# Rounded pair sums for the squares of the neighbourhood heads in a two-block transformer kernel

## The chip, the cores and the metric

One Trainium2 chip, one core. The metric is device microseconds of one execution; before and after are each given as the median of three runs. TensorE (PE) does the matrix products, VectorE (DVE) and ScalarE (ACT) the elementwise work, SyncE (SP) and GpSimd (POOL) issue the transfers.

## The reference, cut to what matters

The reference runs two blocks one after the other on 256 latent and 256 context rows of width 1024, each block with two layers, all in float32. In each layer of the first block one projection of the normalized rows gives, among others, the queries and keys of the neighbourhood attention, 8 heads of 64 features each, and each head's vector is divided by its root mean square:

```python
na = p[..., OFF_NA:].reshape(b_, s_, 3, NA_HEADS, NA_DIM)
nq = rms_norm(na[:, :, 0], g_nq)
nk = rms_norm(na[:, :, 1], g_nk)
# rms_norm: xf * rsqrt(mean(xf * xf, axis=-1) + EPS) * g
```

The change touches only how the sums of squares of nq and nk are formed. Context queries (nq of the 256 context rows) are needed in layer 0 alone, so nq has 512 columns there and 256 in layer 1; nk has 512 in both.

## The kernel before, in words

Everything is kept with features on the 128 partitions and rows (512 of them, context first) along the columns. A weight product in full accuracy is done by `split_product` (L607): weights and activations are each held as a rounded part (type float32r) and a remainder, and three rounded products (L608 to L610) sum into a PSUM bank. ScalarE makes the rounded part of a weight chunk of 128 x 1024 by a copy (`small_hi`, L1529), VectorE the remainder by a subtraction (`small_lo`, L2104). Both run ahead of TensorE by up to three chunks (`split_weights(..., 3)`), and SP loads a chunk into one of six slots once the last user of that slot is done.

nq and nk are four tiles of 128 features each (two heads per tile). The order of the work is written out by hand, one program per engine, and each engine runs its program strictly in order, with waits on the signals of the others. For each of the two names, the loop runs over i = 0 to 4:

- TensorE (`project_heads`, L856): the product of tile i (8 x 3 rounded products), then the square sum of tile i - 1 (`head_sum`, L682, which calls `sum_squares`, L647). The sum is a plain float32 product (L655) of the squares with `pair`, a 128 x 128 matrix of ones in its two 64 x 64 blocks on the diagonal, so that it comes out on all 64 partitions of its head.
- ScalarE (`projected_heads`, L1633): for nk a rounding copy of a cq tile (L1631); the split of a weight chunk ahead; the square of tile i (L1423) into one of four buffers; then for tile i - 1 `rms` (L1405), which is Ln (L1409) and Exp (L1411) on the sum, 1/rms.
- VectorE (`projected_heads`, L2346): the remainder of a weight chunk ahead (L2104); the copy of tile i out of PSUM (L2029); for nk the remainder of a cq tile (L2343); the scaling of tile i - 1 by 1/rms and the gain (`scale_head`, L2333, at L2044); in layer 0, at i = 1 and i = 3, a row block (L2146), two passes over 1024 columns that compute a part of the modulation.

In layer 1 the copy of nq is done by ScalarE behind the square (L1619), and VectorE scales the six cq tiles within nq's loop at i = 1 (`behind`, `scale_cq`). Layer 1 has no row blocks. In nq of layer 1 the sum of the last tile comes behind the next product (ckv, 512 columns); in the other three cases it follows the loop's last product with nothing in between.

The functions in the order TensorE, ScalarE, VectorE:

Of the kernel before, what the change touches and what calls it, by code (L numbers as in the profile page):

```python
# [34 lines left out]
F32 = mybir.dt.float32  # L35
ALU = mybir.AluOpType
ACT = mybir.ActivationFunctionType
AXX = mybir.AxisListType.X

P = 128  # L40
D, L, T, TC = 1024, 2, 256, 256
KT = D // P
TT = T + TC
QL, KVL, NH, NOPE, ROPE, VD = 768, 256, 8, 64, 32, 64
QK = NOPE + ROPE
ND = 64
# [206 lines left out]
def columns(sizes):  # L253

    at, out = 0, {}
    for name, n in sizes:
        out[name] = (at, at + n)
        at += n
    return out, at
# [3 lines left out]
    ("c", 16), ("b_ada", 96), ("g_attn", 16), ("g_mlp", 16), ("g_qa", 12), ("g_kva", 4),  # L263
    ("g_mla_q", 2), ("g_mla_qr", 2), ("g_mla_k", 2), ("g_na_q", 2), ("g_na_k", 2),
    ("pre", 16), ("post", 16), ("mem", 16), ("dt_bias", 16), ("a_log", 16)])
CONST, NCONST = columns([("ident", P), ("ones", P), ("pair", P), ("rot", P), ("half", 2), ("eps", 1), ("one", 1),
                         ("cos", T), ("sin", T)])
CONST2, NCONST2 = columns([("gt", P), ("le", 2 * P), ("ge", P), ("causal", W2), ("strict", W2),
                           ("neg", W2), ("decay", 4 * W2), ("cos", T), ("sin", T), ("conv_w", 64), ("conv_b", 16), ("ssd", 8), ("d_skip", 8)])
# [2 lines left out]
def program(nc, dram, numbers):  # L272
# [3 lines left out]
    with ctx:  # L276
        def sb(name, shape):
            return ctx.enter_context(nc.sbuf_tensor(name, shape, F32))
# [17 lines left out]
        def event(name, *key):  # L296

            assert not numbers or (name, *key) in numbers, (name, *key)
            return sem(name), numbers.get((name, *key), 1)
# [20 lines left out]
        def given(ring_name, key):  # L320
            return rings[ring_name][numbers.get(("slot", ring_name, key), 0)]

        def bank(key):
            return given("bank", key)

# [9 lines left out]
        assert nc.sbuf_base == wide_at + 4 * (16384 + 2 * HALF)  # L335
        x_at = -(-nc.sbuf_base // 32) * 32
        x = sb("x", [P, KT, TT])
        sq_all = sb("sq", [P, 4, TT])
        rs_at = -(-nc.sbuf_base // 32) * 32
        rs_all = sb("rs", [P, 3, TT])  # L340
        cq_last_at = -(-nc.sbuf_base // 32) * 32
# [2 lines left out]
        tmp_at = -(-nc.sbuf_base // 32) * 32  # L344
        tmp_all = sb("tmp", [P, 4, TT])
        par = sb("par", [P, NPARAMS])
        con = sb("con", [P, NCONST])
        mod_ctx = sb("mod_ctx", [P, L, 48])
        amp = sb("amp", [P, 2, KT, 2])
# [21 lines left out]
        def part(name, shape, at):  # L371
            return nc.alloc_sbuf_tensor_at(name, shape, F32R, offset=at)
# [3 lines left out]
        cq_hi = [cq_tmp[:, i, :] for i in range(4)] + [part("cq_hi4", [P, TT], prob_at + 4 * AHEAD * TT)[:, :],  # L376
                                                       part("cq_hi5", [P, TT], cq_last_at)[:, :]]
        cq_lo = part("cq_lo", [P, 6, TT], lowrank_at)
        h_parts = part("h_parts", [P, 2, KT, TT], wide_at)
        h_hi2 = [h_parts[:, 0, :, :], part("h_hi2", [P, KT, TT], wide_at - 4 * HALF)[:, :, :]]  # L380
        h_hi1 = part("h_hi1", [P, KT, TT], yT_at)
# [54 lines left out]
        def c(name):  # L436
            return con[:, CONST[name][0]:CONST[name][1]]

        ident, ones, pair, eps, one = c("ident"), c("ones"), c("pair"), c("eps"), c("one")
        cq = lowrank[:, 0:3072].rearrange("p (k t) -> p k t", k=6)  # L440
        ckv = lowrank[:, 3072:4096].rearrange("p (k t) -> p k t", k=2)
        bias = lowrank[:, :].rearrange("p (q h k) -> p q h k", q=2, h=NH)
# [3 lines left out]
        nq = wide[:, 8192:10240].rearrange("p (h t) -> p h t", h=4)  # L446
        nk = wide[:, 10240:12288].rearrange("p (h t) -> p h t", h=4)
# [128 lines left out]
        def _(pe):  # L576
# [104 lines left out]

            def head_sum(name, i, l, w, among=None):  # L682

                if name in ("nq", "nk"):
                    return sum_squares((name, i), l, 1, w, pair)
                ps = next_bank("ss", (name, i), l, until=("rs_log", (name, i), l), among=among)
                s = given("sq", ((name, i), l, 0))
                pe.wait_ge(*event("squared", (name, i), l, 0))
                mm = pe.matmul(ps[0:QK, 0:w], ones[0:QK, 0:QK], s[0:QK, 0:w], start=True, stop=True)
                full(mm, "ss", (name, i), l)  # L690
# [134 lines left out]
                turn_modulation(0, 1)  # L825

            pe.wait_ge(*event("con_in"))


            for l in range(L):  # L830
# [239 lines left out]
            for lw in range(L):  # L1070
                l = L + lw
# [332 lines left out]
        def _(act):  # L1404
# [132 lines left out]
            for l in range(L):  # L1537
# [74 lines left out]
                def projected(name, i, n, c0):  # L1612

                    split_weights((name, l, i), 3)
                    key = ((name, i), l, 0, 1) if n == 1 else (name, l, i, n)
                    if l and name in ("cq", "nq"):
                        act.wait_ge(*event("psum_full", name, l, i))
                        square(*key, bank((name, l, i))[:, 0:TT - c0])
                        act.activation(heads1[name][:, i, c0:TT], bank((name, l, i))[:, 0:TT - c0],  # L1619
                                       ACT.Copy).then_inc(*signal("copied1", name, l, i))  # L1620
                    else:
                        act.wait_ge(*event("copied", name, l, i))
                        square(*key, heads1[name][:, i, c0:TT])

                def head_rms(name, i, c0):
                    rms((name, i), l, ND, P, TT - c0, ("normed", (name, i), l, 0))
# [391 lines left out]
        def _(dve):  # L2018
# [98 lines left out]
            then(dve.reciprocal(silc[:, 0, :], silc[:, 1, :]))  # L2117
            dve.tensor_tensor(silc[:, 2, :], silc[:, 0, :], p("c"), ALU.mult).then_inc(*signal("silu_c"))
            dve.wait_ge(*event("con_in"))
            dve.wait_ge(*event("silu_c"))  # L2120
            for m in range(16):
                ins = dve.tensor_scalar(c_diag[:, P * m:P * m + P], ident, silc[:, 2, 2 * (m % KT) + m // KT:2 * (m % KT) + m // KT + 1],
# [74 lines left out]
            for l in range(L):  # L2197
# [135 lines left out]
                def scale_head(name, i, c0):  # L2333

                    gain = gq[:, 2 + l:3 + l] if name == "nq" else p("g_na_k", l)
                    dve.wait_ge(*event("squared", (name, i), l, 0))
                    dve.wait_ge(*event(copied_by(name, l), name, l, i))
                    scale_norm((name, i), l, 0, heads1[name][:, i, c0:TT], gain, slice(0, P), TT - c0, ((name, i), l))

                def low_cq(k):  # L2340

                    dve.wait_ge(*event("cq_hi", l, k))
                    dve.tensor_tensor(cq_lo[:, k, t0:TT], cq[:, k, t0:TT], cq_hi[k][:, t0:TT].bitcast(F32),  # L2343
                                      ALU.subtract).then_inc(*signal("cq_lo", l, k))

                def projected_heads(name, c0, behind=None):  # L2346

                    for i in range(5):
                        if i < 4:
                            projected(name, i, c0)  # L2350
                        if name == "nk":
                            low_cq(i)
                        if i and not (behind and i == 4):
                            scale_head(name, i - 1, c0)
                        if i == 1 and behind:
                            behind()
                        if i in (1, 3):
                            row_blocks(1)
# [666 lines left out]
def constants():  # L3025

    i = np.arange(P)
    con = np.zeros((P, NCONST), np.float32)
    put = lambda arr, table, name, v, r=slice(0, P): arr.__setitem__((r, slice(*table[name])), v)
    put(con, CONST, "ident", np.eye(P))  # L3030
    put(con, CONST, "ones", 1.0)
    put(con, CONST, "pair", (i[:, None] // 64 == i[None, :] // 64))
    rot = np.zeros((ROPE, ROPE))
    for b in (0, 16):
        for m in range(8):
            rot[b + m + 8, b + m] = -1.0
            rot[b + m, b + m + 8] = 1.0
    put(con, CONST, "rot", np.kron(np.eye(P // ROPE), rot))
    put(con, CONST, "half", (i[:, None] % 64 // ROPE == np.arange(2)[None, :]))
    put(con, CONST, "eps", EPS)  # L3040
    put(con, CONST, "one", 1.0)
    t = np.arange(T)
    inv = (10000.0 ** (-np.arange(8, dtype=np.float32) / 8)).astype(np.float32)
    row = (t // GRID).astype(np.float32)[None, :] * inv[:, None]
    col = (t % GRID).astype(np.float32)[None, :] * inv[:, None]
    ang = np.concatenate([row, row, col, col])
    put(con, CONST, "cos", np.tile(np.cos(ang), (P // ROPE, 1)))
    put(con, CONST, "sin", np.tile(np.sin(ang), (P // ROPE, 1)))

    con2 = np.zeros((P, NCONST2), np.float32)  # L3050
    causal_pair = lambda f: np.concatenate([f(i[:, None], t[None, :]), f(i[:, None] + P, t[None, P:])], axis=1)
    put(con2, CONST2, "gt", i[:, None] > i[None, :])
    put(con2, CONST2, "le", i[:, None] <= t[None, :])
    put(con2, CONST2, "ge", i[:, None] >= i[None, :])
    put(con2, CONST2, "causal", causal_pair(lambda s, l: s <= l))
    put(con2, CONST2, "strict", causal_pair(lambda s, l: s < l))
    put(con2, CONST2, "neg", causal_pair(lambda s, l: np.where(s < l, 0.0, NEG)))
    log_g = np.log(1.0 - 2.0 ** (-5.0 - np.arange(4)))
    put(con2, CONST2, "decay", np.concatenate([
        causal_pair(lambda s, l: np.where(s <= l, np.exp((l - s) * g), 0.0) * P ** -0.5) for g in log_g], axis=1))  # L3060
    inv = (10000.0 ** (-np.arange(0, P, 2, dtype=np.float32) / P)).astype(np.float32)
    ang = t.astype(np.float32)[None, :] * inv[:, None]
    put(con2, CONST2, "cos", np.concatenate([np.cos(ang), np.cos(ang)]))
    put(con2, CONST2, "sin", np.concatenate([np.sin(ang), -np.sin(ang)]))
    return {"con": con, "con2": con2}
# [20 lines left out]
```

## Time and profile before

| | us |
|---|---|
| median of 3 runs (lowest to highest) | 1908.26 (1906.8 to 1908.39) |
| the profiled execution's own time | 1908.13 |
| its span, first to last instruction | 1906.0 |
| TensorE busy (share of the span) | 1850.8 (97%) |
| VectorE busy | 1354.4 (71%) |
| ScalarE busy | 927.8 (49%) |

Busy times are sums over the span; matrix products are pipelined, so the busy time of TensorE does not say that it runs at its peak. Times inside the execution are counted from the span's first instruction. The heads in question stand at about 99 to 152 us (layer 0) and, in layer 1, at 876 to 893 (nq) and 905 to 932 us (nk).

### The profile page before, as it was taken

Reading aid. Unit: us, or ns where it says so; the run is one execution under the profiler, and the core shown is the slowest. Engines: PE = TensorE matmul, PEld = TensorE weight load, DVE = VectorE, ACT = ScalarE, POOL = GpSimd, SP = SyncE. Lnnn points to the kernel's source line nnn. Section 1 sums busy time; section 2 is a strip of 40 time slices with the busy share of each in tenths; the row PEclk is TensorE's granted clock in tenths of the full one; section 3 lists DMA queues with packets and bytes.
Section 4 is the critical chain, followed back from the end, with each engine's and each line's share of the span. In section 5 each row is a group of like instructions: output and inputs, shape, how many; then the busy total and the mean of one; then the engine's idle time right before and its main releaser. Section 6 shows DMA issues by size and latency. Waiting matters only on the chain.

```text
span 1906.0 us, 29162 instructions
## 1 busy us (share of the span) xinstructions
PE 1850.8 (97%) x11226; PEld 1563.7 (82%) x11226; DVE 1354.4 (71%) x2488; ACT 927.8 (49%) x1695; POOL 28.4 (1%) x57
## 2 busy tenths in 40 slices
PE   7999999999999999999999999999999999999998
PEld 3777656688888888888776899999999889999886
DVE  6665776688898888866477776666777665776674
ACT  3345565554432232335556665545454554554563
POOL 0000000000000000000000000000000000000000
PEclk9999999999999999999999999999999999999999
DMA  7332211254364545414232355555455325454323
GB/s 300 108 122 74 113 41 47 97 177 156 110 232 179 212 183 192 184 67 131 70 118 95 113 183 209 178 180 187 156 166 155 111 98 168 158 165 155 122 89 122
DMA packets 55575, 272.72 MB, mean 143 GB/s; under 512 B 6416, under 2 KB 6544, under 8 KB 38288
## 3 DMA queue, kind: packets, MB, share of 16 engines
q1 hardware_dynamic: 47808, 225.40, 34.3%
q0 software_dynamic: 7632, 45.47, 6.8%
q8 instruction: 91, 1.49, 0.3%
q14 instruction: 44, 0.36, 0.1%
HBM read 269.79 MB, written 1.05 MB: 142 GB/s over the span
## 4 chain that ended last, share of the span: by engine, by line
PE 83%; DVE 9%; ACT 4%; issue 2%; DMA 1%; SPq 0%; ACTq 0%; DVEq 0%
PE bank L608 20%; PE bank L610 19%; PE bank L609 19%; PE bank L957 3%; DVE small_lo L2104 2%; PE bank L644 2%; PE bank L965 2%; PE bank L760 2%; PE bank L1061 1%; PE bank L655 1%; ACT small_hi L1529 1%; DVE wide L2707 1%; DVE w_parts L2091 1%; PE bank L707 1%; PE bank L705 1%
## 5 line engine op out<-in xcount | busy, mean ns | idle before, releaser
L608 PE MATMUL bank<-h_hi,small_hi 128*128 128x256 f32 (+3 forms) x992 | 310.2, 313 | 6.2 <-DVE h_lo L2228 2.6
L610 PE MATMUL bank<-h_hi,small_lo 128*128 128x256 f32 (+3 forms) x992 | 300.4, 303 | 0.0
L609 PE MATMUL bank<-h_lo,small_hi 128*128 128x256 f32 (+3 forms) x992 | 299.3, 302 | 0.0
L2104 DVE TENSOR_TENSOR small_lo<-ring,small_hi 128x1024 fp32r<-128x1024 f32 (+1 forms) x192 | 226.6, 1192 | 101.6 <-ACT small_hi L1529 100.8
L1514 ACT ACTIVATE w_parts<-ring 128x1024 fp32r<-128x1024 f32 x192 | 201.2, 1051 | 163.5 <-PE bank L610 163.5
L609 PE MATMUL bank<-h_parts,w_parts 128*128 128x256 f32 (+1 forms) x784 | 260.7, 332 | 0.0
L2091 DVE TENSOR_TENSOR w_parts<-ring,w_parts 128x1024 fp32r<-128x1024 f32 x192 | 232.8, 1216 | 20.9 <-ACT w_parts L1514 20.9
L609 PE MATMUL bank<-b_parts,w_parts 128*128 128x256 f32 (+1 forms) x656 | 217.1, 331 | 0.0
L1529 ACT ACTIVATE small_hi<-ring 128x1024 fp32r<-128x1024 f32 (+1 forms) x192 | 193.3, 1026 | 29.2 <-PE bank L1278 15.9
L608 PEld LDWEIGHTS bank<-h_hi,small_hi 128*128 128x128 f32 (+2 forms) x992 | 185.8, 187 | 19.5 <-issue 7.8
L609 PEld LDWEIGHTS bank<-h_lo,small_hi 128*128 128x128 f32 (+2 forms) x992 | 184.7, 186 | 10.9 <-issue 2.2
L610 PEld LDWEIGHTS bank<-h_hi,small_lo 128*128 128x128 f32 (+2 forms) x992 | 184.7, 186 | 9.6
L608 PE MATMUL bank<-h_hi,w_parts 128*128 128x256 f32 (+1 forms) x512 | 164.0, 320 | 2.7 <-DVE h_parts L2622 2.7
L609 PEld LDWEIGHTS bank<-h_parts,w_parts 128*128 128x128 f32 x784 | 148.8, 190 | 13.3
L610 PE MATMUL bank<-h_hi,w_parts 128*128 128x256 f32 (+1 forms) x512 | 158.9, 310 | 0.0
L609 PEld LDWEIGHTS bank<-b_parts,w_parts 128*128 128x128 f32 x656 | 124.1, 189 | 12.0
L608 PE MATMUL bank<-b_parts,w_parts 128*128 128x512 f32 (+1 forms) x336 | 127.6, 380 | 0.0
L610 PE MATMUL bank<-b_parts,w_parts 128*128 128x512 f32 (+1 forms) x336 | 127.3, 379 | 0.0
L2146 DVE SCALAR_TENSOR_TENSOR prob<-lowrank,c_rows 128x1024 f32<-128x1024 f32 x96 | 113.4, 1219 | 0.0
L608 PEld LDWEIGHTS bank<-h_hi,w_parts 128*128 128x128 f32 x512 | 97.6, 191 | 17.0 <-issue 12.7
L608 PE MATMUL bank<-h_parts,w_parts 128*128 128x512 f32 (+1 forms) x272 | 103.6, 381 | 2.1 <-DVE h_parts L2591 2.1
L610 PE MATMUL bank<-h_parts,w_parts 128*128 128x512 f32 (+1 forms) x272 | 102.3, 376 | 0.0
(325 smaller groups left out, 3877.5 us busy)
## 6 DMA issues: line engine op xcount, KB each, us to landing
ring<-in_w SPq DMA_DIRECT2D x204, 512.0 KB, 3.5
ring<-in_w SPq DMA_DIRECT2D x96, 1024.0 KB, 4.8
lowrank<-in_rows POOLq DMA_DIRECT2D x24, 1024.0 KB, 5.1
prob<-in_rows POOLq DMA_DIRECT2D x24, 512.0 KB, 3.8
wide<-in_ada SPq DMA_DIRECT2D x8, 1024.0 KB, 9.9
ring<-in_w SPq DMA_DIRECT2D x14, 384.0 KB, 3.2
lowrank<-in_bias POOLq DMA_DIRECT2D x2, 2048.0 KB, 10.9
x<-in_x SPq DMA_DIRECT2D x2, 1024.0 KB, 9.9
```

Of the source, the lines that this page charges most:

```text
L608: pe.matmul(ps, w[0][:, k, :], hi, start=k == 0, stop=False)
L609: pe.matmul(ps, w[0][:, k, :], lo, start=False, stop=False)
L610: return pe.matmul(ps, w[1][:, k, :], hi, start=False, stop=k == nk - 1)
L644: mm = pe.matmul(out, w[:, k, :], src(k), start=first and k == 0, stop=last and k == nk - 1)
L760: mm = pe.transpose(ps[:, P * k:P * k + P], given("prob", (g, u))[:, P * k:P * k + P], ident)
L957: return pe.matmul(ps[:, 0:P * nk], qs[r, a, q:q + P], ks[r, a, 0:P * nk], start=True, stop=True)
L965: mm = pe.matmul(ps[VD * a:VD * a + VD, 0:T], vs[:, k, v:v + VD], turned[:, a, k, :], start=k == 0, stop=k == nk - 1)
L1514: act.activation(w_parts[pair][:, 0, cols], ring[:, slot, cols], ACT.Copy).then_inc(*signal("w_hi", i, a))
L1529: act.activation(small_hi[:, pair, 0:size], small[:, slot, 0:size], ACT.Copy).then_inc(*signal("w_hi", i))
L2091: dve.tensor_tensor(w_parts[pair][:, 1, cols], ring[:, slot, cols], w_parts[pair][:, 0, cols].bitcast(F32), ALU.subtract).then_inc(*signal ...
L2104: dve.tensor_tensor(small_lo[:, slot, 0:size], small[:, slot, 0:size], small_hi[:, pair, 0:size].bitcast(F32), ALU.subtract).then_inc(*sig ...
L2146: ins = dve.scalar_tensor_tensor((product1 if l else product if b < 40 else product2)[:, s, :], w, 1.0, c_rows[:, s, :], ALU.mult, ALU.mul ...
```

## The change

13 of the 16 tiles (nq and nk of two layers) are summed in two parts: i < 3 in all four loops, and i = 3 of nq in layer 1. ScalarE makes a rounded copy of the square into a second buffer of the ring of four, VectorE subtracts it from the square in place, and TensorE sums both parts by two products with a rounded `pair`. `pair` is no longer a part of the table of constants that is loaded at the start; VectorE builds it there out of `ones`, and the plain sums that are left read the same matrix.

```diff
-CONST, NCONST = columns([("ident", P), ("ones", P), ("pair", P), ("rot", P), ("half", 2), ("eps", 1), ("one", 1),
+CONST, NCONST = columns([("ident", P), ("ones", P), ("rot", P), ("half", 2), ("eps", 1), ("one", 1),
                          ("cos", T), ("sin", T)])
...
+        def square_part(key):
+            return sq_r[:, numbers.get(("slot", "sq", key), 0), :]
+
+        def two_sums(name, i, l):
+
+            return name in ("nq", "nk") and (i < 3 or (name == "nq" and l == 1))
...
         par = sb("par", [P, NPARAMS])
+        pair_at = -(-nc.sbuf_base // 32) * 32
+        sb("pair", [P, P])
         con = sb("con", [P, NCONST])
...
+        sq_r = part("sq_r", [P, 4, TT], sq_at)
+        pair_r = part("pair_r", [P, P], pair_at)
...
-        ident, ones, pair, eps, one = c("ident"), c("ones"), c("pair"), c("eps"), c("one")
+        ident, ones, eps, one = c("ident"), c("ones"), c("eps"), c("one")
+        pair = pair_r[:, :].bitcast(F32)
...
             def head_sum(name, i, l, w, among=None):
 
+                if two_sums(name, i, l):
+                    ps = next_bank("ss", (name, i), l, until=("rs_log", (name, i), l), among=among)
+                    pe.wait_ge(*event("square_hi", (name, i), l))
+                    pe.matmul(ps[:, 0:w], pair_r[:, :], square_part(((name, i), l, 1))[:, 0:w], start=True, stop=False)
+                    pe.wait_ge(*event("square_lo", (name, i), l))
+                    mm = pe.matmul(ps[:, 0:w], pair_r[:, :], square_part(((name, i), l, 0))[:, 0:w], start=False, stop=True)
+                    return full(mm, "ss", (name, i), l)
                 if name in ("nq", "nk"):
                     return sum_squares((name, i), l, 1, w, pair)
...
             pe.wait_ge(*event("con_in"))
+            pe.wait_ge(*event("pair_r"))
...
                         act.wait_ge(*event("copied", name, l, i))
                         square(*key, heads1[name][:, i, c0:TT])
+                    if two_sums(name, i, l):
+                        take(act, "sq", ((name, i), l, 1), ("psum_full", "ss", (name, i), l))
+                        act.wait_ge(*event("squared", (name, i), l, 0))
+                        act.activation(square_part(((name, i), l, 1))[:, 0:TT - c0], given("sq", ((name, i), l, 0))[:, 0:TT - c0],
+                                       ACT.Copy).then_inc(*signal("square_hi", (name, i), l))
...
             dve.wait_ge(*event("con_in"))
+            for a in range(2):
+                for b in range(2):
+                    rows, cols = slice(ND * a, ND * a + ND), slice(ND * b, ND * b + ND)
+                    ins = dve.tensor_scalar(pair_r[rows, cols], ones[rows, cols], float(a == b), None, ALU.mult)
+            ins.then_inc(*signal("pair_r"))
             dve.wait_ge(*event("silu_c"))
...
+                def low_square(name, i, w):
+
+                    dve.wait_ge(*event("square_hi", (name, i), l))
+                    dve.tensor_tensor(square_part(((name, i), l, 0))[:, 0:w], given("sq", ((name, i), l, 0))[:, 0:w],
+                                      square_part(((name, i), l, 1))[:, 0:w].bitcast(F32),
+                                      ALU.subtract).then_inc(*signal("square_lo", (name, i), l))
...
                         if i and not (behind and i == 4):
                             scale_head(name, i - 1, c0)
+                        if two_sums(name, i, l) and i < 4:
+                            low_square(name, i, TT - c0)
                         if i == 1 and behind:
                             behind()
                         if i in (1, 3):
...
-    put(con, CONST, "pair", (i[:, None] // 64 == i[None, :] // 64))
```

## Rows read from the trace of the kernel before

**Rows 1.** The page's part 4: the chain that ended last, shares of the span by engine.

```profile
PE 83%; DVE 9%; ACT 4%; issue 2%; DMA 1%; SPq 0%; ACTq 0%; DVEq 0%
```

**Rows 2.** Table of waits, TensorE, whole span: us in total, times, longest us.

```profile
PE bank L608 <- DVE h_parts L2622: 2.7, 1, 2.7
...
PE bank L655 <- ACT sq L1423: 2.0, 3, 0.7
```

**Rows 3.** The chain in order of time, heads of layer 0: start us, us, what.

```profile
109.55 0.23 PE bank L608
...
110.24 0.86 PE bank L655 x2
...
116.60 0.86 PE bank L655 x2
...
123.01 0.70 DVE wide L2029
...
124.51 1.10 PE bank L655 x2
...
150.87 1.10 PE bank L655 x2
```

**Rows 4.** The chain in order of time, products of 256 columns late in layer 1.

```profile
982.58 0.12 PE bank L610
982.69 0.43 PE bank L919 x2
```

**Rows 5.** The page's part 5: weight loads (PEld): busy, mean ns, idle before.

```profile
L609 PEld LDWEIGHTS bank<-h_lo,small_hi 128*128 128x128 f32 (+2 forms) x992 | 184.7, 186 | 10.9 <-issue 2.2
```

**Rows 6.** Timeline of ScalarE: start us, us, instruction, idle before it in brackets.

```profile
111.00 0.63 ACT L1423 ACTIVATE sq<-wide 128x512 f32<-128x512 f32 x1 [2.77 <-DVE wide L2029]
111.54 0.67 ACT L1409 ACTIVATE rs<-bank,con 128x512 f32<-128x512 f32 x1
112.24 0.63 ACT L1411 ACTIVATE rs<-rs 128x512 f32<-128x512 f32 x1
...
132.40 0.62 ACT L1631 ACTIVATE cq_hi<-lowrank 128x512 fp32r<-128x512 f32 x1
...
907.26 0.40 ACT L1631 ACTIVATE cq_hi<-lowrank 128x256 fp32r<-128x256 f32 x1
```

**Rows 7.** Timeline of VectorE, heads of layer 0.

```profile
110.27 0.69 DVE L2029 COPY wide<-bank 128x512 f32<-128x512 f32 x1 [0.79 <-PE bank L610]
113.00 0.75 DVE L2044 SCALAR_TENSOR_TENSOR wide<-wide,gq,rs 128x512 f32<-128x512 f32 x1 [2.04 <-ACT rs L1411]
...
115.96 1.22 DVE L2104 TENSOR_TENSOR small_lo<-ring,small_hi 128x1024 fp32r<-128x1024 f32 x1
117.10 0.68 DVE L2029 COPY wide<-bank 128x512 f32<-128x512 f32 x1
...
136.63 0.69 DVE L2029 COPY wide<-bank 128x512 f32<-128x512 f32 x1 [1.41 <-PE bank L610]
137.24 0.68 DVE L2343 TENSOR_TENSOR cq_lo<-lowrank,cq_hi 128x512 fp32r<-128x512 f32 x1
```

**Rows 8.** Timelines of VectorE and TensorE, heads of layer 1.

```profile
881.73 0.48 DVE L2044 SCALAR_TENSOR_TENSOR wide<-wide,gq,rs 128x256 f32<-128x256 f32 x1 [0.98 <-ACT rs L1411]
882.13 2.46 DVE L2044 SCALAR_TENSOR_TENSOR lowrank<-lowrank,par,rs 128x256 f32<-128x256 f32 x6
...
886.54 0.59 PE L655 MATMUL bank<-sq,con 128*128 128x256 f32 x2
...
923.31 0.69 DVE L2029 COPY wide<-bank 128x512 f32<-128x512 f32 x1 [1.26 <-PE bank L610]
```

**Rows 9.** The chain in order of time, start of the execution.

```profile
13.27 9.92 DMA x<-in_x
```

**Rows 10.** Stretches behind h_parts' wait: engines' busy us, then granted clock, DMA share, GB/s.

```profile
1152.00:1154.00 2.00, 1.51 (x11) 1.54 (x12) 2.00 (x6) 1.17 (x3) 0.00 (x0) 0.89 0.99 404
1154.00:1156.00 2.00, 2.00 (x11) 2.00 (x11) 2.00 (x6) 1.15 (x4) 0.00 (x0) 0.50 0.91 388
...
1158.00:1160.00 2.00, 2.00 (x19) 2.00 (x18) 1.53 (x2) 0.20 (x1) 0.00 (x0) 1.00 0.00 0
```

More of the change, by code:

```diff
@@ L337, in program @@
         x = sb("x", [P, KT, TT])
+        sq_at = -(-nc.sbuf_base // 32) * 32
         sq_all = sb("sq", [P, 4, TT])
+        assert nc.sbuf_base == sq_at + 4 * 4 * TT
         rs_at = -(-nc.sbuf_base // 32) * 32
```

## The prediction

> **What bounds the kernel now.** I read the chain of waits first, because it says which engine sets the end. TensorE holds 83% of it [rows 1]: the end moves with TensorE's time, or with whatever keeps TensorE waiting. The next question is where TensorE waits in the part that the diff touches. In the table of TensorE's waits the square sums (L655) have three waits for ScalarE's squares, 2.0 us in all, 0.7 the longest [rows 2]. The chain shows where: in layer 0 each of the two projections (nq, then nk) ends with a sum for which no product is left as cover. At 123.01 VectorE copies the last nq tile, ScalarE squares it, the sum starts at 124.51; nk's starts at 150.87 in the same way [rows 3]. From copy to sum that is 1.50 us.
>
> The other rows price one sum. With 512 columns it holds the chain for 0.86 us, as a pair of records, while one rounded product holds it for 0.23 us [rows 3]. With 256 columns it is 0.43 against 0.12 us [rows 4].
>
> **TensorE's part.** Two rounded products replace each of 13 plain ones. Nine have 512 columns (three each of nq and nk in layer 0, three of nk in layer 1): 0.86 - 2 x 0.23 = 0.40 us less each. Four have 256 (nq in layer 1): 0.43 - 2 x 0.12 = 0.19 us less each. In all 9 x 0.40 + 4 x 0.19 = 4.4 us.
>
> A load of 128 weights takes 0.19 us [rows 5], and yet rounded products of 256 columns, each with its own load, follow each other by 0.12 us [rows 4]: the loads overlap. [...]
>
> **What is added beside it.** ScalarE rounds each square by a copy, which waits for the square itself and stands ahead of Ln and Exp of the tile before. VectorE subtracts, after the scaling of the tile before and ahead of the row block. Nearest rows: the rounding copy of cq lasts 0.62 us [rows 6], its subtraction 0.68 us [rows 7]. An instruction behind another on ScalarE starts 0.54 us after it (square, then Ln); one that waits for the one before starts 0.70 us after it, 0.03 us past its end (Ln 0.67, then Exp) [rows 6]. So the rounding puts off Ln by 0.64 us (0.54 if the wait costs nothing, 0.70 as with Exp). On VectorE a copy of 0.69 us is followed by the subtraction of cq 0.61 us later [rows 7], an overlap of 0.08; so I take 0.60 to 0.61 for the new subtraction too (bounds 0.54, twice that overlap, and 0.68, none), and 0.67 for a scaling of 0.75.
>
> **Layer 0.** These engines work in a ring from one tile's copy to the next: copy, square, (rounding), Ln and Exp of the tile before, scaling, (subtraction), row block at i = 1 and 3, weight remainder, next copy. All of it is in order on VectorE, so a late scaling makes the next copy late. In nq the copy of tile 1 starts at 110.27, the scaling of tile 0 at 113.00 (2.73 later), the remainder at 115.96 (2.96 later, row block included), the next copy at 117.10 (1.14 later): 6.83 us, in which VectorE waits for nothing of TensorE's next product [rows 7]. TensorE's own period is 116.60 - 110.24 = 6.36 us [rows 3], after the change 5.96. The ring grows by 0.64 + 0.61 = 1.25 us: 8.08 us with the row block. The next one has none: 2.73 + 0.67 + 1.14 = 4.54 us before, 5.79 after. Copy 1 is bound by TensorE and stays at 110.27, so copy 3 starts at 110.27 + 8.08 + 5.79 = 124.14 and the closing sum at 124.14 + 1.50 = 125.64, against 124.51 [rows 3]: **1.13 us later**. TensorE, 0.8 us faster by then, only waits longer: first for the subtraction of tile 2, then for the last square.
>
> In nk copy 1 starts at 136.63 [rows 7], and the ring is the same: the subtraction of cq behind the copy (L2343) runs while ScalarE squares, its rounding (L1631) behind Exp. From 136.63 + 1.13 = 137.76: + 8.08 + 5.79 = 151.63, about 0.1 more since ScalarE's weight split then comes last, + 1.50 = 153.2, against 150.87 [rows 3]. Layer 0 is **2.3 us later** (bounds 1.9 and 2.8, from the four rings at 1.25 +- 0.12).
>
> **Layer 1, nq.** With 256 columns a rounding takes some 0.31 us of ScalarE (the cq copy lasts 0.40 [rows 6]) and a subtraction some 0.35 of VectorE. Here the scaling of tile 0 starts at 881.73, with the six scalings of cq right behind it, 0.40 later (2.46 us, 2.38 without the overlap) [rows 8]. After: 882.04 + 0.40 + 0.35 (subtraction 1) + 2.38 + 1.14 (remainder) + 0.40 (scaling 1) + 0.41 (subtraction 2) = 887.12, so the third sum, at 886.54 in the trace [rows 8], ends at some 887.3 rather than 886.97. The fourth, behind a projection of 512 columns, keeps its 0.19. Together **0.1 us later** (bounds -0.8, all four through, and +0.5).
>
> **Layer 1, nk.** No row block. The ring is 5.79 us by the sum above, TensorE's period 5.96: here TensorE still decides, as it does in the trace, where copy 2 waits 1.26 us for it [rows 8]. The first two gains come through; the third is lost, since the closing sum waits for the last copy anyway: **0.8 us earlier** (bounds 0, the margin being 0.2 us, and 1.2).
>
> **Start and rest.** Four small VectorE instructions, 64 columns each, build the pair matrix ahead of the diagonals. The loads at the start cover them: that of x alone holds the chain for 9.92 us [rows 9]. Without the cover they cost less than 4 x 0.68 = 2.7 us, four subtractions of 512 columns. The table of constants loads 128 columns (64 KB) less, 0.17 us at the 388 GB/s of [rows 10]. I take 0 (bounds -0.2 and 0). The loads of weights wait for projections and row blocks, which move by less than their lead of two or three tiles. The ring of four square buffers is now used twice per tile; its holder two tiles back has been summed by then.
>
> Sum: 2.3 + 0.1 - 0.8 + 0 = **+1.6 us**. The profiled execution took 1908.13 us (span 1906.0), 0.13 under the median of 1908.26, so I say 1909.8.
>
> **Rivals.** *All of TensorE's saving arrives:* -4.4 us, 1903.9. It needs rings below 5.96 us; the one with the row block has 6.83 us before anything is added [rows 7]. Chance 0.09. *Layer 0 comes out even* (its rings grow by half of what I say): -0.7, 1907.5. Chance 0.06.
>
> *The clock falls in the new waits.* Around 122.4 and 149.9 TensorE will do one short product within some 3 us. The trace has a like place: TensorE waits 2.7 us for h_parts (L2622) [rows 2], and a few products later the granted clock is 0.50, the lower level: 11 products of 256 columns start in 2 us [rows 10], where 17 fit at 0.12, so 0.7 us is lost in these 2 us alone; for a whole fall I take 1.5 us, twice as much (an estimate: the clock is at the full level again two windows on). Against it: it is one place, and its wait is longer than the 2.4 us at most that I expect of either new one (from 123.3 to 125.64, and as long in nk). The point that decides: both waits of layer 0, each over 2 us, drop it. Then 1.6 + 2 x 1.5 = +4.6, 1912.9: slower. Chance 0.10. One of them alone gives 1911.3 (0.12). [...]
>
> *The products are not rounded ones* and take as long as before: no saving, layer 0's delay stays: 2.3 + 0.5 + 0 = +2.8, 1911.1. Against it: the projections have the same operand types and run at 0.23. Chance 0.03.
>
> **Numbers.** 0.2% is 3.8 us, about what a measurement of this kernel tells from no change. My forecast has 0.60, and with the even layer 0, one fall of the clock and the unrounded products 0.81 lie within it; faster 0.09, slower 0.10. The range leaves out the first rival; its low end is the even layer 0 less the 1.5 us by which the fastest run lay under the median, 1906.0, its high end two falls of the clock, 1912.9.
>
> **What would show it.** Right: sums of 0.46 us on the chain in 13 places; the closing sums at 125.6 and 153.2, with longer waits for ScalarE's squares; row products and weight remainders of VectorE without gaps in layer 0's heads; nk's closing sum in layer 1 0.8 us nearer to nk's start. Wrong: copies of layer 0 that still wait for TensorE, a rounding that does not put off Ln, a total below 1906, or a granted clock of 0.5 near 124 or 152.

## The result and the profile after

The changed kernel takes 1914.44 us in the median (1911.99 to 1915.75), the kernel before, run beside it, 1906.76 us (1905.97 to 1908.39): a ratio of 1.0036 with an interval of 1.0027 to 1.0045. It is slower, by some 7 us where the forecast said +1.6 us and the range ended at 1912.9. The profiled execution took 1915.75 us, with a span of 1913.7 us and a mean granted clock of 0.993 (the profile gives the clock as a share of full speed; in stretches of 2 us the traces here read 1.00 nearly everywhere and nowhere less than 0.50, which is called the lower level below).

The chain of waits of the kernel after shows that the end no longer moves with TensorE as much as it did [rows 1]; VectorE's and ScalarE's shares have grown.

```profile
PE 79%; DVE 11%; ACT 5%; issue 2%; DMA 2%; SPq 0%; DVEq 0%; ACTq 0%
```

The table of TensorE's waits over the span (us in total, times, longest us) says what for. The closing sums wait 5.1 us for squares instead of 2.0 [rows 2], and there is a new wait, of the second product of a two-part sum (L703) for VectorE's subtraction.

```profile
PE bank L669 <- ACT sq L1445: 5.1, 3, 2.1
...
PE bank L622 <- DVE h_parts L2663: 2.7, 1, 2.7
PE bank L703 <- DVE sq_r L2375: 2.6, 3, 0.9
```

The ring of layer 0 in nq, first on ScalarE, in the timeline of the kernel after: start us, us, instruction, idle before it in brackets. Before, Ln started 0.54 us after the square [rows 6]. Now the rounding starts 0.72 us after the square for which it waits, and Ln 0.54 us behind that.

```profile
109.62 0.63 ACT L1445 ACTIVATE sq<-wide 128x512 f32<-128x512 f32 x1 [2.05 <-DVE wide L2056]
110.34 0.63 ACT L1649 ACTIVATE sq_r<-sq 128x512 fp32r<-128x512 f32 x1
110.88 0.67 ACT L1431 ACTIVATE rs<-bank,con 128x512 f32<-128x512 f32 x1
```

The timeline of VectorE in the same ring, from the copy of tile 1 to that of tile 3, answers to [rows 7]:

```profile
108.90 0.69 DVE L2056 COPY wide<-bank 128x512 f32<-128x512 f32 x1
112.35 0.75 DVE L2071 SCALAR_TENSOR_TENSOR wide<-wide,gq,rs 128x512 f32<-128x512 f32 x1 [2.76 <-ACT rs L1433]
113.02 0.69 DVE L2375 TENSOR_TENSOR sq_r<-sq,sq_r 128x512 fp32r<-128x512 f32 x1
113.62 1.22 DVE L2178 SCALAR_TENSOR_TENSOR probT<-ring,c_rows 128x1024 f32<-128x1024 f32 x1
...
115.91 1.22 DVE L2131 TENSOR_TENSOR small_lo<-ring,small_hi 128x1024 fp32r<-128x1024 f32 x1
117.05 0.68 DVE L2056 COPY wide<-bank 128x512 f32<-128x512 f32 x1
...
122.90 0.69 DVE L2056 COPY wide<-bank 128x512 f32<-128x512 f32 x1
```

The subtraction stands between scaling and row block and holds VectorE for 0.60 us. From copy to copy it is 117.05 - 108.90 = 8.15 us with the row block and 5.85 without. VectorE never waits for TensorE in it, only for 1/rms.

The timeline of TensorE at the end of nq: the two products of a sum follow each other by 0.23 us as long as nothing is late. The third sum then waits 0.91 us for the subtraction between its products, and the closing sum 1.99 us for the last square.

```profile
114.65 0.40 PE L701 MATMUL bank<-sq_r,pair_r 128*128 128x512 f32 x1
114.88 0.39 PE L703 MATMUL bank<-sq_r,pair_r 128*128 128x512 f32 x1
...
121.91 0.50 PE L703 MATMUL bank<-sq_r,pair_r 128*128 128x512 f32 x1 [0.91 <-DVE sq_r L2375]
124.39 2.05 PE L669 MATMUL bank<-sq,pair_r 128*128 128x512 f32 x2 [1.99 <-ACT sq L1445]
```

That closing sum lasts 2.05 us where it lasted 1.10 us [rows 3]. The stretches of the kernel after show why (stretch, its length, busy us of TensorE, its weight loads, VectorE, ScalarE and GpSimd with counts, then the granted clock, DMA share, GB/s). The first five are behind nq's closing sum, the others behind nk's:

```profile
122.00:124.00 2.00, 0.41 (x1) 0.09 (x1) 1.59 (x2) 0.38 (x1) 0.00 (x0) 0.92 0.81 305
124.00:126.00 2.00, 1.60 (x3) 0.84 (x3) 0.37 (x1) 1.46 (x3) 0.00 (x0) 0.50 0.50 203
126.00:128.00 2.00, 2.00 (x6) 1.38 (x5) 2.00 (x4) 1.43 (x3) 0.00 (x0) 0.50 0.00 0
128.00:130.00 2.00, 2.00 (x6) 1.60 (x5) 1.95 (x4) 1.35 (x2) 0.00 (x0) 0.50 0.04 8
130.00:132.00 2.00, 2.00 (x9) 1.56 (x8) 0.61 (x1) 0.00 (x0) 0.00 (x0) 0.87 0.00 0
...
154.00:156.00 2.00, 0.97 (x1) 0.50 (x2) 0.82 (x2) 1.71 (x3) 0.00 (x0) 0.60 0.76 299
156.00:158.00 2.00, 2.00 (x5) 0.19 (x3) 1.74 (x2) 1.44 (x4) 0.00 (x0) 0.50 0.00 0
158.00:160.00 2.00, 2.00 (x4) 0.97 (x4) 2.00 (x6) 1.04 (x2) 0.00 (x0) 0.50 0.00 0
160.00:162.00 2.00, 2.00 (x9) 1.13 (x8) 1.90 (x5) 0.00 (x0) 0.00 (x0) 0.69 0.78 252
```

In each of the two waits the granted clock falls to 0.50 (the row that ends at 124 us has 0.92 already, and the sum starts at 124.39), and it stays there for some 6.8 us. (A row at 0.50 counts as its whole 2 us, one at 1.00 as none; so the first five rows are 0.3 + 3 x 2 + 0.5 us.) In that time a product of 512 columns holds the chain for 0.43 us instead of 0.23. This is the rival "the clock falls in the new waits" of the prediction.

What it costs is read from pairs of events with no other change between them. From nq's closing sum to nk's copy 1 it was 136.63 - 124.51 = 12.12 us [rows 3, 7]; after, it is 139.42 - 124.39 = 15.03 us, **2.9 us more**. From nk's closing sum to a later pair of float32 sums (L689 before, L710 after) the chains have, before and after (the first line after is one of the slowed products behind nq's sum):

```profile
161.83 0.86 PE bank L689 x2
```

```profile
126.44 0.43 PE bank L622
...
155.03 2.05 PE bank L669 x2
...
168.96 0.86 PE bank L710 x2
```

10.96 us before, with 150.87 from [rows 3], and 13.93 us after: **3.0 us more**.

The whole account, from the starts of the same products in the two profiled executions: start -1.4 us (explained below), layer 0's rings +2.6, the two falls +5.9, the stretch from there to 242 us -0.7 (the trace of before has a fall in it, at 232 to 235 us, the one after none), layer 1's nq +0.6, its nk -0.8, the fall behind h_parts, longer than that of [rows 10], +0.7. That is +6.9 of the 7.7 us between the spans; the rest is spread thinly over layer 1 and the end.

### The profile page after: what moved, and what is told of

The parts are those of the page before. It is cut to its first block, busy times and chain, and to the rows that moved or that the text cites. A ratio compares the mean times of both kernels' runs of the same rounds, so it can differ in the third digit from the quotient of the medians.

```text
span 1913.7 us, 29205 instructions
## 1 busy us (share of the span) xinstructions
PE 1852.1 (97%) x11226; PEld 1566.4 (82%) x11226; DVE 1362.0 (71%) x2505; ACT 935.0 (49%) x1708; POOL 28.4 (1%) x57
## 4 chain that ended last, share of the span: by engine, by line
PE 79%; DVE 11%; ACT 5%; issue 2%; DMA 2%; SPq 0%; DVEq 0%; ACTq 0%
PE bank L622 19%; PE bank L624 19%; PE bank L623 19%; DVE small_lo L2131 3%; PE bank L979 2%; PE bank L658 2%; PE bank L987 2%; PE bank L781 2%; DMA wide<-in_ada 2%; PE bank L1083 1%; ACT small_hi L1551 1%; PE bank L669 1%; DVE wide L2748 1%; DVE w_parts L2118 1%; PE bank L1300 1%
```

## The experiments

Each ratio is to the kernel before on the same chip; L numbers are those of the kernel after unless said otherwise.

### Which layer

```diff
-            return name in ("nq", "nk") and (i < 3 or (name == "nq" and l == 1))
+            return l == 1 and name in ("nq", "nk") and (i < 3 or name == "nq")
```

> Two sums in layer 1 alone. Ring theory: the loss of the change is made in layer 0, where the ring with the row block outlasts TensorE's period and the closing sums come 1.2 us late each, and each such wait ends in a fall of the granted clock worth 2.9 us. Without layer 0 some -0.4 us against the kernel before is left (nq +0.4, nk -0.8), ratio 0.9998, and no stretch at the lower clock near 124 or 155 us. Rival, the pair matrix and the start: these are kept here, so at least half of the loss would stay, ratio above 1.0015.

Measured: 1907.38 us, ratio 0.9999 (0.999 to 1.0009). The other half, with `l == 0 and ... and i < 3`:

> Two sums in layer 0 alone. Ring theory: the whole loss and a little more, +7 to +9 us against the kernel before, ratio 1.004, with two stretches at the lower clock behind the closing sums of nq and nk. Rival, the pair matrix and the start: about the same as with layer 1 alone, half of the loss.

Measured: 1913.16 us, ratio 1.0036 (1.0023 to 1.0049), the same as the whole change. Its trace has the lower clock behind both closing sums of layer 0 again (0.50, 0.50 and 0.51 in the stretches from 124 to 130 us, 0.50 in those from 154 to 160). So the loss lies in layer 0; layer 1's gain in nk and its loss in nq cancel. The rival is out as well: the pair matrix and the start are in the layer 1 kernel too, and it loses nothing that can be told.

### The ring or the clock

The fillers give TensorE rounded products on operands at hand (results overwritten) during layer 0's waits: eight ahead of a closing sum, four ahead of the first product of the third sum. The rings keep their length: in the run, the closing sums stand 15.42 and 15.52 us behind copy 1, against 15.49 and 15.61 in the kernel after.

```diff
+                for _ in range(8 if l == 0 and name in (("nq", 3), ("nk", 3)) else 0):
+                    pe.matmul(ps[:, :], pair_r[:, :], h_hi1[:, 0, :], start=True, stop=True)
...
+                    for _ in range(4 if l == 0 and i == 2 else 0):
+                        pe.matmul(ps[:, :], pair_r[:, :], h_hi1[:, 0, :], start=True, stop=True)
```

> The changed kernel with TensorE kept at work in layer 0's two waits: 4 rounded products ahead of the first part of tile 2's sum and 8 ahead of the closing sum, 0.23 us each, into the bank that the sum then overwrites. If TensorE's idling makes the clock fall: granted clock 1.0 from 100 to 170 us, and 2 x 2.9 = 5.8 us come back, +1.5 to +2.5 us against the kernel before, ratio 1.001; the closing sums stay 1.2 us late. Rival, the fall has another cause than these waits: it stays, ratio 1.004, and the extra products cost up to 2 us more.

Measured: 1909.57 us, ratio 1.0013 (1.0004 to 1.0022). The stretches of this kernel behind the two closing sums show no lower clock:

```profile
124.00:126.00 2.00, 2.00 (x8) 1.31 (x8) 0.87 (x2) 1.90 (x4) 0.00 (x0) 1.00 0.16 66
...
154.00:156.00 2.00, 2.00 (x13) 1.47 (x12) 2.00 (x5) 0.94 (x2) 0.00 (x0) 1.00 0.00 0
```

More work on TensorE makes the kernel faster: 1.0036 - 1.0013 is 4.4 us by the points of the ratios, which is what the two falls cost the median (the profiled execution shows 5.9). The 2.5 us that are left are what the rings and layer 1 cost, against my 1.6.

Then the fillers in one place at a time:

```diff
-                for _ in range(8 if l == 0 and name in (("nq", 3), ("nk", 3)) else 0):
+                for _ in range(8 if l == 0 and name == ("nq", 3) else 0):
...
-                    for _ in range(4 if l == 0 and i == 2 else 0):
+                    for _ in range(4 if l == 0 and i == 2 and name == "nq" else 0):
```

> The changed kernel with the filler products in nq's waits of layer 0 alone. If each fall of the clock belongs to its own wait and costs the same, the lower clock behind nk's closing sum stays, the one behind nq's goes, and the time lies halfway between the kernel with both fillers and the changed one: a ratio of 1.0024 (1.002 to 1.003). Rival: nk's fall hangs on nq's; then neither is left and the ratio is 1.0013.

> The changed kernel with the filler products in nk's waits alone. If each fall belongs to its own wait, the one behind nq's closing sum stays, the one behind nk's goes, ratio 1.0024 (1.002 to 1.003). If nk's fall carries nearly all of the loss, 1.0013; if nq's does, 1.0036.

Measured: with the filler in nq 1913.09 us, 1.0033 (1.002 to 1.0045); with the filler in nk 1911.18 us, 1.0023 (1.0014 to 1.0032). Each fall belongs to its own wait: the trace with nq filled has a granted clock of 1.00 from 120 to 132 us and 0.50 from 154 to 160; with nk filled it is 1.00 from 150 to 162 us and lower behind nq's sum. The shares are not equal as I expected. By the points of the ratios nk's filler gives back 2.5 us alone and nq's 0.6; added as the second one, nq's gives 1.9 and nk's 3.8. The intervals are as wide as these differences, so only "nk's more than nq's" is likely. A possible reason is in the trace with nk filled, where nq's fall is a short one:

```profile
122.00:124.00 2.00, 0.22 (x1) 0.25 (x2) 0.97 (x2) 1.00 (x2) 0.00 (x0) 1.00 0.97 387
124.00:126.00 2.00, 2.00 (x4) 1.05 (x4) 0.99 (x2) 1.38 (x3) 0.00 (x0) 0.56 0.12 49
126.00:128.00 2.00, 2.00 (x7) 1.57 (x6) 2.00 (x5) 1.97 (x4) 0.00 (x0) 0.59 0.00 0
128.00:130.00 2.00, 2.00 (x11) 1.63 (x10) 1.85 (x4) 0.28 (x1) 0.00 (x0) 1.00 0.03 8
```

At 0.56 and 0.59 for 4 us and full on both sides it lasted some 3.4 us, half of what the kernel after shows at the same place. The profiled execution, 1909.61 us, is also the fastest of its ten. So the fall at this place can be short or long; that this varies from one execution to the next of the same kernel is shown below, by the kernel with the rounded product alone.

### A shorter ring

First the row block out of the long link, to i = 0, ahead of the first ring:

```diff
+                        if i == 0:
+                            row_blocks(1)
                         if i and not (behind and i == 4):
                             scale_head(name, i - 1, c0)
...
-                        if i in (1, 3):
+                        if i == 3:
                             row_blocks(1)
```

> The changed kernel with layer 0's row block of i = 1 moved to i = 0, where VectorE waits anyway. Ring theory: no ring holds a row block any more, 5.8 us against a period of TensorE of 5.96, so TensorE decides: both closing sums come some 0.8 us earlier than in the kernel before, no fall of the clock, some -2 us against the kernel before, ratio 0.999. Rival, the added work itself (rounding and subtraction in the ring) is too long even without the row block: closing sums later than before, the clock falls, ratio above 1.002.

Measured: 1909.08 us, ratio 1.0005 (0.9996 to 1.0015), some 3 us short of what I expected. nq came out: its copies stand at 108.91, 114.77 and 120.64, 5.86 us apart, and the clock stays up (1.00 from 118 to 130 us, the closing sum at 122.13 after a wait of 1.16 us). nk did not: its copies at 134.25 and 141.23 are 6.98 us apart. The timelines of ScalarE and VectorE of this kernel show what is late: the rounding of a weight chunk waits 0.90 us for the chunk's DMA, the remainder waits for the rounding, and the copy stands behind the remainder.

```profile
139.00 1.06 ACT L1551 ACTIVATE small_hi<-ring 128x1024 fp32r<-128x1024 f32 x1 [0.90 <-DMA ring<-in_w]
```

```profile
140.09 1.23 DVE L2131 TENSOR_TENSOR small_lo<-ring,small_hi 128x1024 fp32r<-128x1024 f32 x1 [1.02 <-ACT small_hi L1551]
141.23 0.68 DVE L2056 COPY wide<-bank 128x512 f32<-128x512 f32 x1
```

nk's closing sum is late again, and the clock is at its lower level for some 6.8 us from 148.6 us on (0.65, 0.50, 0.50 and 0.65 in the stretches from 148 to 156 us). In this kernel no wait for a subtraction stands ahead of the closing sum's; TensorE's timeline has that one wait alone:

```profile
148.68 2.05 PE L669 MATMUL bank<-sq,pair_r 128*128 128x512 f32 x2 [2.08 <-ACT sq L1445]
```

So the copy has to go ahead of the remainder, which TensorE needs three chunks later, and not the row block away:

```diff
-                    split_weights((name, l, i), 3)
+                    if name not in ("nq", "nk"):
+                        split_weights((name, l, i), 3)
...
                         if name == "nk":
                             low_cq(i)
+                        if i < 4:
+                            split_weights((name, l, i), 3)
                         if i and not (behind and i == 4):
```

> The changed kernel, but VectorE copies a heads' tile out of PSUM before it makes the weight remainder, not after; the remainder (1.14 us) then fits in its wait of some 2 us for Exp. Ring theory: the rings shrink to 7.0 us with the row block and 4.7 without, together below two of TensorE's periods (11.9), so the closing sums of layer 0 come 0.8 us earlier than in the kernel before, without a fall of the clock: -1.6 in layer 0, +0.4 - 0.8 in layer 1, some -2 us, ratio 0.999. Rival, late weights or the clock keep the loss whatever the order: ratio 1.001 or more.

Measured: 1905.72 us, ratio 0.9993 (0.9984 to 1.0002). Direction as expected; by itself not yet to be told from the kernel before. The six cq scalings of layer 1 were moved next, from i = 1, where the third sum waits for the subtraction behind them, to i = 2:

```diff
-                        if i == 1 and behind:
+                        if i == 2 and behind:
                             behind()
```

> As the one with the copy first, and in layer 1 the six scalings of cq moved from i = 1 to i = 2 of nq's loop, behind the subtraction of tile 2. If they are what makes nq's third sum of layer 1 late, 0.5 to 0.6 us more come back, some -2.6 us, ratio 0.9986. Rival, that sum waits for something else: no further gain, 0.999.

Measured: 1904.52 us (1902.78 to 1904.87), ratio 0.9985 (0.9976 to 0.9994), as expected and **faster than both kernels**. The order of the copy alone, in the kernel before, is the control:

> The kernel before with the copy ahead of the weight remainder and nothing else. Its copies of tiles 1 and 3 wait for TensorE anyway, so the closing sums can't move: the same, ratio 1.000 within 0.0007, and what the copy-first kernel gains belongs to the split sums. Rival, the order alone is the gain: ratio 0.999 here too.

Measured: 1906.91 us, ratio 0.9998 (0.9989 to 1.0007). So the order by itself gains nothing that can be told. The control leaves out the move of the cq scalings, but in the trace of before TensorE has no wait from 876 to 893 us that this move could shorten. The gain is then that of the two-part sums, once copy and cq scalings are out of their way; it shows clear of noise only with both moves. VectorE's timeline of e7 in nq of layer 0 shows the ring cut to 7.01 and 4.90 us from copy to copy:

```profile
109.82 0.69 DVE L2056 COPY wide<-bank 128x512 f32<-128x512 f32 x1 [2.67 <-PE bank L624]
...
116.83 0.69 DVE L2056 COPY wide<-bank 128x512 f32<-128x512 f32 x1
...
121.73 0.69 DVE L2056 COPY wide<-bank 128x512 f32<-128x512 f32 x1
```

and TensorE's that the closing sum waits 1.02 us, lasts 1.10 us again, and that the clock stays at 1.00:

```profile
123.23 1.10 PE L669 MATMUL bank<-sq,pair_r 128*128 128x512 f32 x2 [1.02 <-ACT sq L1445]
```

```profile
124.00:126.00 2.00, 2.00 (x10) 1.51 (x9) 1.54 (x2) 1.87 (x4) 0.00 (x0) 1.00 0.93 379
```

### How long a wait it takes

Here the sum is the first product alone: VectorE's subtraction and the second product are left out, and with them the remainder of the squares.

```diff
-                    pe.matmul(ps[:, 0:w], pair_r[:, :], square_part(((name, i), l, 1))[:, 0:w], start=True, stop=False)
-                    pe.wait_ge(*event("square_lo", (name, i), l))
-                    mm = pe.matmul(ps[:, 0:w], pair_r[:, :], square_part(((name, i), l, 0))[:, 0:w], start=False, stop=True)
+                    mm = pe.matmul(ps[:, 0:w], pair_r[:, :], square_part(((name, i), l, 1))[:, 0:w], start=True, stop=True)
...
-                        if two_sums(name, i, l) and i < 4:
-                            low_square(name, i, TT - c0)
```

> The changed kernel without the remainders of the squares: no subtraction, and the sum is the rounded product alone. Its rings are 0.6 us shorter each: 7.5 and 5.2 us, copy 3 some 12.7 us behind copy 1 rather than 13.9, the closing sums of layer 0 about where they were before (-0.1 to +0.1 us each). If the ring's length is what matters, the loss of 1.2 us per loop is gone, but TensorE has still less to do and waits 2 us or more there, so the clock may fall: with falls +4 to +6 us, ratio 1.002 to 1.003, without them -1 us, 0.9995. Rival, each added instruction costs by itself: the loss shrinks by half only, closing sums some 0.6 us late.

Measured: 1908.28 us, ratio 1.0007 (0.9998 to 1.0016), between the two cases that I had given. The copies of nq are 7.55 and 5.44 us apart (the ring without a subtraction), and as TensorE is done sooner, its closing sum waits longer than in the kernel after. The closing sums stand 14.48 (nq) and 15.01 us (nk) behind copy 1, against 14.24 before: later than I had expected. Yet the clock stayed up there:

```profile
124.07 1.10 PE L669 MATMUL bank<-sq,pair_r 128*128 128x512 f32 x2 [2.77 <-ACT sq L1443]
```

```profile
122.00:124.00 2.00, 0.00 (x0) 0.00 (x0) 1.26 (x2) 0.71 (x2) 0.00 (x0) 1.00 0.92 297
124.00:126.00 2.00, 1.93 (x7) 1.32 (x8) 0.70 (x2) 1.83 (x4) 0.00 (x0) 1.00 0.56 227
```

Behind nk's, after a wait of 3.31 us, it fell for some 3.4 us (0.80, 0.50 and 0.85 in the stretches from 152 to 158 us). A second execution of the same kernel was profiled:

> The same kernel as e9_high_only (the rounded product alone; the remainder part of the squares is left out), looked at once more. If a wait of over 3 us always lowers the clock, the stretch of low clock that e9 did not show behind nq's closing sum is there now, and about 3 us with it. If a wait of that length is not enough by itself, the clock stays up again behind nq's sum, and only nk's may fall.

Measured: 1909.12 us in one execution. Now the clock did fall behind nq's closing sum (0.50 and 0.66 in these stretches of the second execution), for some 3.4 us, and behind nk's for some 6.8 (0.82, 0.50, 0.50 and 0.50 from 150 to 158 us):

```profile
124.00:126.00 2.00, 2.00 (x7) 1.54 (x6) 1.79 (x2) 1.87 (x5) 0.00 (x0) 0.50 0.12 47
126.00:128.00 2.00, 2.00 (x7) 1.61 (x6) 2.00 (x6) 0.99 (x2) 0.00 (x0) 0.66 0.03 8
```

The waits were the same as in the first execution, 2.77 and 3.31 us. So neither of the two expectations holds as it was put: the wait of 2.77 us lowered the clock once and once not, and the fall behind the one of 3.31 us was short once and long once. What decides it was not found.

## Why the prediction was wrong

**Where it failed.** The sum that gives +1.6 us has no term for the clock. The fall of the clock stands beside it as a rival, with a chance of 0.10 for both waits and "for a whole fall I take 1.5 us". The rival's mechanism and its two places were right, and so was what would show it ("a granted clock of 0.5 near 124 or 152"). Two steps of it failed.

The first is the argument that kept it out of the sum: "it is one place, and its wait is longer than the 2.4 us at most that I expect of either new one". It is not one place. The trace of before has three more falls ahead of that one, two of them at waits shorter than 2.4 us. First the waits, in TensorE's timeline, then the stretches (columns as above):

```profile
25.93 1.13 PE L819 MATMUL bank<-sq,con 128*128 128x512 f32 x2 [1.92 <-DVE sq L2242]
...
232.11 1.11 PE L760 MATMUL bank<-con,prob 128*128 128x128 f32 x4 [1.41 <-DVE prob L2069]
```

```profile
28.00:30.00 2.00, 2.00 (x5) 0.47 (x5) 1.90 (x5) 1.37 (x3) 0.00 (x0) 0.50 1.00 416
...
232.00:234.00 2.00, 1.89 (x6) 1.38 (x7) 1.93 (x7) 1.95 (x7) 0.00 (x0) 0.50 0.96 410
```

The third follows a wait of 2.59 us, with 0.50 from 42 to 44 us. So the length of the expected waits was no argument against a fall. They came out shorter than expected, 1.99 and 2.08 us, and both dropped the clock. Each stands behind one product that itself waited 0.9 us, but that this is needed is not shown: with the row block moved, the wait of 2.08 us in nk dropped it without one.

The second is the size. The price came from the one fall that I read, of some 3.4 us [rows 10] (its stretch from 1156 to 1158 us has 0.76). For that fall it was near, though not by its count: two of the 11 products of the stretch from 1154 to 1156 us began before it, and nine start in it, 0.21 us apart. TensorE's timeline of the kernel before, from the last product at the old pace to the first one back at it:

```profile
1153.41 0.30 PE L609 MATMUL bank<-h_parts,w_parts 128*128 128x256 f32 x1
1153.53 0.39 PE L610 MATMUL bank<-h_hi,w_parts 128*128 128x256 f32 x1
1153.72 0.42 PE L608 MATMUL bank<-h_hi,w_parts 128*128 128x256 f32 x1
1153.94 0.41 PE L609 MATMUL bank<-h_parts,w_parts 128*128 128x256 f32 x1
...
1156.92 0.30 PE L608 MATMUL bank<-h_hi,w_parts 128*128 128x256 f32 x1
1157.06 0.28 PE L609 MATMUL bank<-h_parts,w_parts 128*128 128x256 f32 x1
```

From 1153.53 to 1157.06 us 17 products start, in 3.53 us where 17 x 0.12 = 2.04 would do: 1.5 us. Behind nq and nk the low clock lasted 6.8 us and cost 2.9 and 3.0 us, so the rival stood at +4.6 us where its own terms, rightly sized, give 1.6 + 5.9 = +7.5 us, against 7.7 measured.

**What was right, by its terms.**

- *Rounded products are cheaper.* L703 follows L701 by 0.23 us (512 columns, with records of 0.40 and 0.39 us that overlap; 0.12 with 256, at 886.45 and 886.57), as taken. The loads of weights did not stand in the way: the two products of 256 columns have a load of 0.19 us each and follow each other by 0.12 us.
- *The ring.* Forecast 8.08 and 5.79 us, measured 8.15 and 5.85. Of the 1.25 us more I had put 0.64 on the rounding; it is 0.72 (Ln 1.26 us behind the square instead of 0.54), just over the upper bound. The subtraction is 0.60.
- *The closing sums.* nq's stands 124.39 - 108.90 = 15.49 us behind copy 1 instead of 14.24: 1.25 us later, forecast 1.13. nk's 155.03 - 139.42 = 15.61 instead of 14.24: 1.37 later. Layer 0 without the clock: +2.6, forecast +2.3, bounds 1.9 to 2.8.
- *Layer 1, nk.* Copy 1 to closing sum was 931.17 - 916.94 = 14.23 us and is 937.49 - 924.08 = 13.41: 0.8 us earlier, as forecast.

**Smaller misses.** Layer 1's nq costs 0.6 us, not 0.1. The chain on VectorE is as I had it (from scaling 0 at 888.56 to the end of subtraction 2 at some 893.6, 5.07 us against a forecast of 5.08). Missed is TensorE behind it: the record of the product that ends the wait is longer (0.39 us instead of 0.28), and the next projection product starts 0.53 us after it, not 0.12; why is not known.

```profile
893.68 0.39 PE L703 MATMUL bank<-sq_r,pair_r 128*128 128x256 f32 x1 [0.77 <-DVE sq_r L2375]
```

The start came 1.4 us earlier, where my bound was -0.2. It is not the change: the trace of before has a granted clock of 0.79, 0.50 and 0.86 in the three stretches from 26 to 32 us, the one after 1.00 in all three. The kernel before with only the copy order moved has 1.00 there too, and its copy 1 at 108.75, 1.5 us earlier than the trace of before and as early as the kernel after.

**The chances.** Slower had 0.10. The forecast without the clock was near: with both waits filled the kernel has +2.5 us (0.8 to 4.2) against +1.6, and in the profiled executions the terms come to 2.6 + 0.6 - 0.8 = +2.4. That 7.5 and the measured 7.7 us lie so close has luck in it: the start, the stretch to 242 us and h_parts, to which the change does nothing, gave -1.4, -0.7 and +0.7, and 0.8 us is spread over the rest. The executions of the kernel after spread over 3.8 us, those of the kernel before beside it over 2.4, which fits falls that vary in length.

## What to carry to other kernels

Here a saving on the bound engine was lost because the work that pays for it sits in a ring through other engines that was already longer than that engine's period (with the row block 6.83 against 6.36 us before the change, 8.15 against 5.95 after it, from 114.65 to 120.60 in TensorE's timeline). Write down the ring's links first, and look for a link that nobody needs yet (here the weight remainder) to move behind the copy that everybody waits for. Price a wait of TensorE not by its length alone: read the granted clock behind it, in several executions and at all its falls in the trace that you have, because here the low clock behind waits of 1.99 and 2.08 us cost 2.9 and 3.0 us. Filling a wait with throwaway products is a quick test for it (the clock then read 1.00 behind both sums, and the median fell by 4.4 us by the points of the ratios).

## What was not expected of the hardware

- The lower clock level came for some 3.4 us or for some 6.8 us at the same place of the same kernel's order: behind nq's closing sum 6.8 us (kernel after), 3.4 us (nk filled), none or 3.4 us (the two executions with the rounded product alone). Behind h_parts, where nothing was changed, it was 3.4 us before [rows 10] and 6.8 us after (0.50 from 1158 to 1164 us).
- A wait of 2.77 us in which TensorE did nothing at all left the clock at 1.00 in one execution, while waits of 1.99 to 2.08 us dropped it at all seven places where a trace has one behind the heads of layer 0: in six with a wait of 0.9 us and one product ahead of them (both heads of the kernel after and of the layer 0 half, and one each of the two with one filler), in one without (nk with the row block moved). In the kernel after a second fall began some 30 us behind the first (at some 124 and 154 us).
- The record of a product that ends a wait was longer than that of one in a row: 0.50 against 0.39 us at 512 columns, 0.39 against 0.28 at 256 (the profile models the ends of products). At 256 columns the next product came 0.53 us after it.
